# GpSimd in place of ScalarE issues the rotary exchange transfers of a three-block transformer kernel; the latent rotations stand one block earlier

**Profile.** The page is one execution under the profiler, slowest core; times in us unless marked ns, Lnnn a source line. Parts: engine busy times, 40 slices in busy tenths (PEclk is TensorE's granted clock), DMA queues, the critical chain, the costliest instruction groups (busy, mean ns, idle before and its releaser), DMA issues.

```text
span 1626.2 us, 32153 instructions
## 1 busy us (share of the span) xinstructions
PE 1607.7 (99%) x13616; PEld 1577.4 (97%) x13616; DVE 1154.4 (71%) x1730; ACT 867.9 (53%) x1305; POOL 40.6 (2%) x59
## 2 busy tenths in 40 slices
PE   9999999999999999999999999999999999999998
PEld 9999999999999999999999999999999999999998
DVE  7588878758666768967974966668576545886777
ACT  5456544646444455565365654445755545464554
POOL 3030000000000000000000000000000000000000
PEclk9999999999999999999999999999999999999999
DMA  9984457545656575436663465555555454555563
GB/s 321 286 261 146 160 198 251 182 132 192 207 171 207 168 251 196 162 137 202 213 240 136 168 220 176 202 180 177 174 180 173 143 182 142 183 174 202 181 199 101
DMA packets 83967, 308.12 MB, mean 189 GB/s; under 512 B 11024, under 2 KB 11184, under 8 KB 81616
## 3 DMA queue, kind: packets, MB, share of 16 engines
q1 hardware_dynamic: 77280, 279.33, 50.9%
q0 software_dynamic: 5648, 24.35, 4.9%
q10 hardware_dynamic: 896, 2.39, 0.6%
HBM read 300.41 MB, written 6.29 MB: 189 GB/s over the span
## 4 chain that ended last, share of the span: by engine, by line
PE 83%; DVE 9%; DMA 3%; ACT 2%; issue 2%; ACTq 0%; SPq 0%; DVEq 0%
PE general L625 52%; PE general L629 14%; PE scores L667 5%; DVE weights_lo L1629 3%; PE attention_out L667 3%; PE probs_transposed L667 3%; DMA raw_weights<-in_stream 2%; PE attention_out L819 2%; PE scores L752 1%; ACT weights_hi L1157 1%; PE probs_transposed L771 1%; DVE x_tok L1700 1%; DVE x_tok L1703 1%; PE scores L843 1%; DVE xT_lo_part L1639 1%
## 5 line engine op out<-in xcount | busy, mean ns | idle before, releaser
L1629 DVE TENSOR_TENSOR weights_lo<-raw_weights,weights_hi 128x1024 fp32r<-128x1024 f32 x525 | 632.8, 1222 | 365.4 <-ACT weights_hi L1157 362.6
L1157 ACT ACTIVATE weights_hi<-raw_weights 128x1024 fp32r<-128x1024 f32 x525 | 552.7, 1058 | 394.6 <-PE general L625 199.2
L625 PE MATMUL general<-xT_hi_part,weights_hi 128*128 128x256 f32 x2432 | 681.3, 280 | 3.1 <-DVE weights_lo L1629 2.9
L625 PE MATMUL general<-xT_lo_part,weights_hi 128*128 128x256 f32 x2432 | 674.7, 277 | 0.0
L625 PE MATMUL general<-xT_hi_part,weights_lo 128*128 128x256 f32 x2432 | 674.7, 277 | 0.0
L625 PEld LDWEIGHTS general<-xT_hi_part,weights_hi 128*128 128x128 f32 x2432 | 458.1, 188 | 9.3 <-issue 7.6
L625 PEld LDWEIGHTS general<-xT_hi_part,weights_lo 128*128 128x128 f32 x2432 | 458.3, 188 | 0.0
L625 PEld LDWEIGHTS general<-xT_lo_part,weights_hi 128*128 128x128 f32 x2432 | 457.7, 188 | 0.4
L1969 DVE SCALAR_TENSOR_TENSOR exp_ring<-general,param_cols,exp_ring 128x255 f32<-128x255 f32 (+1 forms) x176 | 76.8, 478 | 46.1 <-ACT exp_ring L1358 44.5
L1358 ACT ACTIVATE exp_ring<-general,param_cols 128x256 f32<-128x256 f32 x88 | 45.0, 561 | 69.3 <-PE general L625 69.3
L629 PE MATMUL general<-weights_hi,xT_hi_part 128*128 128x256 f32 x272 | 76.6, 282 | 0.6 <-DVE weights_lo L1629 0.4
(11 more groups left out here) (321 smaller groups left out, 2929.3 us busy)
## 6 DMA issues: line engine op xcount, KB each, us to landing
raw_weights<-in_stream SPq DMA_DIRECT2D x525, 512.0 KB, 4.2
attention_area<-in_ln_rows POOLq DMA_DIRECT2D x9, 1024.0 KB, 4.9
bias_scratch<-in_rpb POOLq DMA_DIRECT2D x32, 96.0 KB, 11.3
attention_area<-bias_scratch POOLq DMA_DIRECT2D x2, 1536.0 KB, 8.6
attn_outputs<-gates ACTq DMA_DIRECT2D x16, 128.0 KB, 6.3
memT_hi<-memT_scratch POOLq DMA_DIRECT2D x2, 1024.0 KB, 5.9
memT_lo<-memT_scratch POOLq DMA_DIRECT2D x2, 1024.0 KB, 9.8
attention_area<-in_mem SPq DMA_DIRECT2D x2, 512.0 KB, 5.5
```

What stands on the lines that cost most here:

```text
L625: ins = nc.tensor.matmul(ps[b][0:m, half * T:half * T + T], w[wk][:, half * m:half * m + m], x[xk_], start=first, stop=last, skip_group_ch ...
L1157: nc.scalar.activation(hi_half(h), raw_half(h), ACT.Copy).then_inc(*hi_done.more())
L1629: nc.vector.tensor_tensor(lo_half(h), raw_half(h), hi_half(h).bitcast(F32), ALU.subtract).then_inc(*lo_done.more())
```

**Old kernel.**

- median of 3 runs: 1628.53 us (1627.35 to 1631.65)
- the profiled execution, its own time: 1628.23 us
- its span in the trace: 1626.2 us
- PE busy: 99% of the span
- DVE, ACT, POOL busy: 71%, 53%, 2%
- mean granted PE clock: 0.998

**Task.**

```python
def rope(x, pos):                       # first kind, 64 per head: halves of 32
    x1, x2 = x[..., :half], x[..., half:]
    return concatenate([x1 * cos - x2 * sin, x2 * cos + x1 * sin], axis=-1)

def diff_attention(q, k, v, lam, pos):  # branch a: q and k of 8 half-heads are rotated
    q = rope(q, pos) * HEAD_DIM ** -0.5
    k = rope(k, pos)
    ...
def _mla(c_q, c_kv, k_rope, positions, ...):   # "latent" heads of the post layer
    q = (_rms_norm(c_q, q_norm) @ w_uq).reshape(B, S, 8, 96)
    q = concatenate([q[..., :64], _rope(q[..., 64:], positions)], axis=-1)
    kv = (_rms_norm(c_kv, kv_norm) @ w_ukv).reshape(B, S, 8, 128)
    k_pe = broadcast_to(_rope(k_rope), (B, S, 8, 32))
    k = concatenate([kv[..., :64], k_pe], axis=-1)
    ...
```

**Change tried.** The function `swap` moves from ACT's program to POOL's. In l0 and l1 POOL issues the exchange of qa ahead of the load of the bias table and that of ka behind it. In the post layer POOL issues the exchange of `kraw`, and that of the queries in two parts, each after two of the four uq blocks (64 KB a transfer); ropes 2 and 3 wait for the second part. PE's program notes the ropes 0 and 1 behind uk and the ropes 2 to 4 behind uv, and the block of gate 7 comes after all of them; the order of PE's matmuls stays the same.

```diff
-    "swapped_k_in": (0, 4, 4, 2),
+    "swapped_k_in": (0, 4, 4, 4),
@@ PE, post layer
             for i in range(2):
                 linear(("uk", i), [part[:, 3:5, :] for part in XO], 2, True)
             for i in range(2):
+                AT[(stage.name, ("rope", i))] = state["tile"] // HALF_TILES
+            for i in range(2):
                 linear(("uv", i), [part[:, 3:5, :] for part in XO], 2, False)
-            for i in range(5):
+            for i in range(2, 5):
                 AT[(stage.name, ("rope", i))] = state["tile"] // HALF_TILES
-                if i == 1:
-                    filler(("gate", 7))
-            for key in (("dq", 0), ("dq", 1)):
+            for key in (("gate", 7), ("dq", 0), ("dq", 1)):
                 filler(key)
@@ ACT, l0 and l1
-                    if i == 1:
-                        for k in range(2):
-                            act.wait_ge(*when_read((name, k)))
-                        for p0 in (0, 64):
-                            swap(swapped[:, 2 * n - 2:2 * n + 2, :], raw[:, 2 * n - 2:2 * n + 2, :], p0, 32,
-                                 swapped_in[n // 2])
@@ ACT, post layer
-            act.wait_ge(*cT_hi.at(2))
-            swap(swapped[:, 8, :], kraw, 64, 16, swapped_in[1])
...
-            for i in range(4):
-                act.wait_ge(*when_read(("uq", i)))
-            swap(swapped[:, 0:8, :], qm, 64, 16, swapped_in[0])
@@ DVE, post layer
-                dve.wait_ge(*swapped_in[0].at(1))
+                dve.wait_ge(*(swapped_in[0].at(1), swapped_in[1].at(3))[n // 2])
...
-            dve.wait_ge(*swapped_in[1].at(1))
@@ POOL
+            def swap(dst, src, p0, width, landed_):
+
+                pool.dma_start(dst[p0:p0 + width], src[p0 + width:p0 + 2 * width]).then_inc(*landed_.more())
+                pool.dma_start(dst[p0 + width:p0 + 2 * width], src[p0:p0 + width]).then_inc(*landed_.more())
+
+            def swap_heads(n, name):
+
+                at = slice(4 * n, 4 * n + 4)
+                for i in range(2):
+                    pool.wait_ge(*when_read((name, i)))
+                for p0 in (0, 64):
+                    swap(swapped[:, at, :], raw[:, at, :], p0, 32, swapped_in[n])
@@ POOL, l0 and l1
                 pool.wait_ge(*x_ready.at(-1))
+                swap_heads(0, "qa")
                 pool.wait_ge(*bias_built.at(-1))
                 pool.dma_start(bias_rows, a["bias_scratch"][l]).then_inc(*bias_in.more())
+                swap_heads(1, "ka")
@@ POOL, post layer
+            pool.wait_ge(*cT_hi.at(2))
+            swap(swapped[:, 8, :], kraw, 64, 16, swapped_in[1])
+            for n in range(2):
+                for i in range(2):
+                    pool.wait_ge(*when_read(("uq", 2 * n + i)))
+                swap(swapped[:, 4 * n:4 * n + 4, :], qm[:, 4 * n:4 * n + 4, :], 64, 16, swapped_in[n])
```

More of the change, by code:

```diff
@@ L1168, in evacuate @@
                 nc.scalar.activation(dst, src[:, :].rearrange("p (c w) -> p c w", w=T), func, **kw).then_inc(*read(key))
-            def swap(dst, src, p0, width, landed_):
-                nc.scalar.dma_start(dst[p0:p0 + width], src[p0 + width:p0 + 2 * width]).then_inc(*landed_.more())
-                nc.scalar.dma_start(dst[p0 + width:p0 + 2 * width], src[p0:p0 + width]).then_inc(*landed_.more())
             def gains(name, gain, bias, between=None):
```

**Predicted.** TensorE was taken as the bound, busy 1607.7 of 1626.2 us, with at most 4.4 us to gain in the latent stage. Latent +1.0 and layers 0, on the median 1628.53, gave 1629.5 us, own range 1627.5 to 1631.5.

**After the run.** Run time stayed within half a per cent, up by 0.13%.

The changed kernel takes 1631.86 us (median of 20 runs) beside 1629.06 us for the kernel before on the same chips. The ratio is 1.0013, with a 95% interval of 1.0007 to 1.0019: 2.1 us slower, between 1.1 and 3.1. The plain medians lie 2.8 us apart; the ratio leaves out one execution of the kernel before that took 2115.52 us, and it is what I use. By the bound of 0.3% it is no change, but the interval leaves out zero. The forecast was +1.0 us (1629.5).

What follows compares the result with a forecast made beforehand.

Steps and rivals of the forecast that it cites:

- What bounds the kernel: Whole kernel: TensorE busy 1607.7 of 1626.2 us; the latent stall costs 4.4 us, the most the post-layer part can give.
- (a) to (c): Latent stage, VectorE: low part 2 ends at 1182.91, ropes 0 and 1 at 1187.06, ropes 2 to 4 at 1195.56.
- (d), the stop: Latent stage: low parts 4 and 5 come after the ropes, so PE stops 3.8 us in front of dq 1.
- (d), the clock: Latent stage: half clock behind PE's stop costs 1.6 us before and after the change, so it cancels.
- two such stretches, +2.6: Latent stage, slow end of the range: two half-clock stretches behind PE's stop make the sum +2.6 us.
- Where the latent exchange lands: Latent stage: GpSimd's first half, issued by about 1175.0, lands in time for rope 0 at 1182.9.
- the late rival: Latent stage: the exchange's first half lands late, +1.4 us on rope 0 and PE, 1630.9; chance 0.12.
- The first layer: First layer: ka exchange lands at 78.6 behind the bias table, hidden by 2.7 us; 0 us, ends -1.5 and +1.5.
- the slower rival: First layer: ka exchange lands with the two 1 MB writes at 84.7; +5.0 us there, 1634.5 in all; chance 0.13.
- The sum: Whole kernel: +1.0 us from the latent stage and 0 from the layers, +1.0 us, 1629.5.

Runs made afterwards that it cites:

- order_alone: Kernel before with only the new order, low parts 4 and 5 after the ropes; ScalarE still issues every exchange: ratio 1.0034, +5.5 us.
- issue_alone: Changed kernel with the rope order of before; GpSimd issues every exchange, the latent one in two parts: ratio 0.9989, -1.8 us to the kernel before.
- gate7_back: Changed kernel with gate 7 put back ahead of ropes 2 to 4, ropes 0 and 1 still at uk: ratio 0.9965, -5.7 us to the kernel before.
- filled_16: Changed kernel with 16 extra products filling PE's stop ahead of dq 1: ratio 0.9989, -1.8 us to the kernel before.
- post_alone: Changed kernel with the two layers' exchanges issued by ScalarE as before: ratio 1.0021, +3.4 us to the kernel before.
- layers_alone: Kernel before with only the two layers' exchanges issued by GpSimd, latent stage as before: ratio 0.9994, -1.0 us.
- late_first: Changed kernel with both halves of the latent exchange issued after the fourth uq block: ratio 1.0020, +3.3 us to the kernel before.
- ka_late: Changed kernel with the first layer's ka exchange issued behind the two 1 MB writes: ratio 1.0068, +11.1 us to the kernel before.

**Why the prediction was right, and where not.**

*What bounds the kernel.* Right. Without the stop the stretch takes 16.34 us and the kernel is 4.2 to 5.7 us faster, each with an uncertainty of over 1 us, where 4.4 was named as the most that the latent stage could give.

*(a) to (c).* Right to 0.1 us. From gate 7 on, low part 2 was to end at 0.87 and ended at 0.77; rope 2 was to start at 6.20 and did (1190.22 - 1184.02); ropes 2 to 4 were to end at 13.52, and low part 4 follows them at 13.45.

*(d), the stop.* Right: 3.8 us in front of dq 1 was the forecast, 3.76 the trace. order_alone, issue_alone and gate7_back show that this order is what costs the time.

*(d), the clock.* This term of the sum was mis-sized. "I take the same clock loss behind it, 1.6 us, on both sides; it cancels." In the two profiles it did not: 2.7 us stand against 1.6. Before, the stop stood ahead of the scores and the slow stretch came 1.7 us after it; in the changed kernel's profile the clock falls before the stop is over, and 5.36 us of dq 1 run at half clock. So the latent stage costs 1.1 + 1.1 = 2.2 us more than before instead of 1.0: 22.98 against 19.16 + 1.6 gives the same 2.2. filled_16 shows that the slow clock costs time, by taking it away. The prediction had allowed for this: two such stretches, +2.6, were one end of its range.

How firm is the 2.2? It is the difference of one execution each, and both terms move. With the changed order post_alone's trace has 21.98 us (slow clock 1.7 us), which is only 1.2 more than before's 20.8; with the latent order and issuing of before, layers_alone's trace has 18.39 us, a stop of 1.89 and no slow clock. That 2.2 comes so near to the measured 2.1 is in part luck.

*Where the latent exchange lands.* "In time" was right; rope 0 waits for nothing. GpSimd's issues go out 0.48 us each, at 1180.18 as well, while VectorE runs L1613. The rule of the Trainium skill that was weighed (SBUF — State Buffer, "SBUF: two separate sides") names VectorE operations in a two-port mode as what keeps GpSimd from writing descriptors, not such a subtraction of two tensors, and the trace agrees: none of these issues is longer than 0.49 us. late_first shows 6.9 us from issue to landing, 2.5 less than the 9.36 by which the late rival was priced; 6.9 us from the issue at 1177.20 would be 1184.1, before rope 0's 1184.82. That rival fell.

*The first layer.* Hidden, as forecast, but with less cover: the exchange landed at 80.1 and not at 78.6, and rope 2's start at 80.11 leaves 1.5 us before PE would stop (85.38 - 80.11 - 3.81 in ka_late), against 2.7. That the slower rival priced a late exchange as a stop of PE with a slow clock behind it was right (ka_late). Its mechanism, a queue that doesn't finish the exchange ahead of the writes issued after it, wasn't seen: in the changed kernel's trace the exchange landed at 80.1 and the writes at 83.7 and 87.4.

*The sum.* 2.2 us from the latent stage and an unsettled 0 to -1 of the layers make +1.2 to +2.2; 2.1 was measured. The profiled execution's +5.1 us of span (1631.3 against 1626.2) is more than the runs say. Behind the first layer it was 1.8 us ahead of the profile before (ScalarE's table load stands at 157.12 and not at 158.90), at gate 7 it is 2.0 us behind. These 3.8 us gathered in several steps, the largest 0.9, in a part of the kernel that the latent edit doesn't touch, and order_alone's trace, with ScalarE issuing, loses 2.0 us there too. What they are is open; layers_alone's trace, with GpSimd issuing in the layers, loses 0.3.

**What to carry to other kernels.**

Before moving a step forward in an in-order engine, list what it jumps over and when each of those is needed: rope 4 was ready 5.7 us sooner (13.4 us behind gate 7 instead of 19.1), and of the two subtractions of 1.2 us each that it had jumped over the first came 3.8 us too late. Issuing from another engine and reordering were worth -4.2 to -5.7 us together in one order and +2.1 in the other, so try them apart. And price a stop of PE by its length and by the slow clock behind it, which cost 1.7 to 2.7 us on top of stops of 3.8 us here; a stop that can't be removed may be worth filling.

**What was not expected of the hardware.**

Behind a stop of 1.89 us before the latent scores the granted clock stayed full (a stretch of layers_alone, whose scores began at 1198.83; columns as in the earlier trace rows):

```profile
1201.00:1204.00 3.00, 3.00 (x28) 3.00 (x28) 2.97 (x5) 0.00 (x0) 0.00 (x0) 1.00 0.83 247
```

One of 2.7 was followed by 3.25 us at 0.50, one of 3.76 by 5.36 us, one of 3.77 by some 3.4 us. Dummy products in a stop of 3.8 us kept the clock at 1.00 and made the kernel 0.24% faster than it was without them. The same 128 KB exchange, issued at the same point by ScalarE, landed 7.5 us later in one trace and 9.36 in another.
